# Shifted sections of a scheduled list, and gate columns in four column groups

**Trace summary.** One profiled execution on the slowest core, in us unless ns is written; L12 is line 12 of the kernel. 1 busy time (PEld: TensorE's weight loads), 2 busy tenths in 40 slices (PEclk: granted clock), 3 DMA queues, 4 the chain that ended last, 5 costly groups with the idle time before them and its releaser, 6 DMA issues.

```text
span 872.2 us, 14981 instructions; the slowest of 8 cores (865.3 to 872.2 us)
## 1 busy us (share of the span) xinstructions
PE 812.2 (93%) x4791; PEld 403.7 (46%) x4791; DVE 416.1 (48%) x799; ACT 367.4 (42%) x731; POOL 215.1 (25%) x242
## 2 busy tenths in 40 slices
PE   1399879899999999999998999999999999999996
PEld 0244434644455544544444444444444444444474
DVE  1135938888678577854311354223343233333143
ACT  4257646765577647442222143431333412340131
POOL 5012523447346433521240310011000111001110
PEclk9999989989999999999999999999999999999999
DMA  9999764555679897999979420321003200021021
GB/s 157 182 159 200 130 134 87 134 156 146 194 171 206 181 207 159 140 241 194 212 154 173 130 99 1 121 98 49 25 0 122 98 36 37 1 95 50 26 74 50
DMA packets 72213, 105.31 MB, mean 121 GB/s; under 512 B 2964, under 2 KB 58076, under 8 KB 72136
## 3 DMA queue, kind: packets, MB, share of 16 engines
q0 software_dynamic: 39200, 40.96, 32.7%
q1 hardware_dynamic: 32936, 63.39, 21.9%
HBM read 120.71 MB, written 22.49 MB: 164 GB/s over the span
## 4 chain that ended last, share of the span: by engine, by line
PE 84%; DMA 10%; issue 2%; POOL 1%; DVE 1%; ACT 1%; another core or an unknown queue 0%; DVEq 0%; SPq 0%; ACTq 0%; POOLq 0%
PE ps L505 82%; DMA W<-w_in 5%; DMA W<-w_down 3%; PE ps L516 2%; DMA x<-xp 1%; DMA tmpo<-b_ada 1%; DVE csb L556 1%; POOL W L576 0%; POOL nb L545 0%; POOL xr L576 0%; ACT nb L535 0%; POOL mx L576 0%; DVE SS L545 0%; DVE kd L545 0%
## 5 line engine op out<-in xcount | busy, mean ns | idle before, releaser
L505 PE MATMUL ps<-h,W 128*128 128x512 bf16 (+1 forms) x2048 | 415.3, 361 | 3.7 <-DMA W<-w_in 1.5
L505 PEld LDWEIGHTS ps<-h,W 128*128 128x128 bf16 x2048 | 188.1, 98 | 209.2 <-issue 11.7
L505 PE MATMUL ps<-W,uT 128*128 128x512 bf16 (+1 forms) x1120 | 237.5, 373 | 2.2 <-DMA W<-w_down 2.2
L545 POOL TENSOR_TENSOR x<-x,tmpo 128x512 f32<-128x512 f32 x66 | 84.9, 1288 | 419.8 <-DVE tmpo L545 418.6
L535 ACT ACTIVATE sb<-ps 128x512 bf16<-128x512 f32 (+1 forms) x177 | 94.8, 538 | 207.5 <-PE ps L505 197.1
L505 PEld LDWEIGHTS ps<-W,uT 128*128 128x128 bf16 x1120 | 109.1, 98 | 126.1 <-issue 3.1
L545 DVE TENSOR_TENSOR uT<-sb,ps 128x512 bf16<-128x512 bf16 (+1 forms) x160 | 96.7, 608 | 129.6 <-ACT sb L535 124.5
L545 DVE TENSOR_TENSOR tmpo<-ps,G 128x512 f32<-128x512 f32 (+1 forms) x67 | 45.5, 680 | 152.8 <-PE ps L505 139.8
L535 ACT ACTIVATE nb<-x 128x1024 bf16<-128x1024 f32 x46 | 48.4, 1053 | 152.2 <-POOL x L545 61.9
L505 PE MATMUL ps<-W,mx 128*128 128x512 bf16 x256 | 58.6, 379 | 0.9 <-DVE SS L545 0.9
L552 DVE TENSOR_SCALAR h<-ps,modT 128x256 bf16<-128x256 bf16 x128 | 43.7, 403 | 26.7 <-PE ps L516 26.4
(11 more groups left out here) (149 smaller groups left out, 640.6 us busy)
## 6 DMA issues: line engine op xcount, KB each, us to landing
x<-x SPq DMA_DIRECT2D x51, 512.0 KB, 5.2
x<-xp SPq DMA_DIRECT2D x28, 512.0 KB, 6.9
W<-w_up POOLq DMA_DIRECT2D x8, 1024.0 KB, 25.4
W<-w_down POOLq DMA_DIRECT2D x8, 1024.0 KB, 29.3
yp<-x SPq DMA_DIRECT2D x16, 512.0 KB, 2.7
W<-w_in POOLq DMA_DIRECT2D x7, 1024.0 KB, 57.7
XA<-w_ada POOLq DMA_DIRECT2D x6, 1024.0 KB, 14.2
W<-w_ada POOLq DMA_DIRECT2D x4, 1024.0 KB, 13.7
```

The costliest lines, as they stand in the source:

```text
L505: ins = e.matmul(_r(o_), lhsT=_r(l_), rhs=_r(r_), start=st, stop=sp_, skip_group_check=True)
L545: return _c(lambda e: e.tensor_tensor(out=_r(out), in0=_r(in0), in1=_r(in1), op=op), cost)
```

**Timings so far.**

| | before |
|---|---|
| time, median of the runs | 874.11 us |
| time of the profiled execution | 874.09 us |
| its span on the slowest core | 872.2 us |
| spans of the eight cores | 865.3 to 872.2 us |
| granted TensorE clock, mean of a core | 0.990 to 0.994 |
| TensorE matmul busy | 812.2 us, 93% |
| VectorE busy | 416.1 us, 48% |
| ScalarE busy | 367.4 us, 42% |
| GpSimd busy | 215.1 us, 25% |

**Reference program.**

```python
mod = silu(c) @ w_ada + b_ada                  # 6 x 1024: shift, scale, gate of both sub-layers
sh1, sc1, g1, sh2, sc2, g2 = split(mod, 6)
h = rms_norm(x) * (1 + sc1) + sh1
q, f, i, g, gb, gc, hv = split(h @ w_in)
# four heads: S_t = diag(f_t) S_{t-1} + (1 - f_t) outer i_t;  o_t = S_t^T q_t
# 512 channels: y = gb * causal_conv3(gc * hv)
x = x + g1 * (concat[norm(o) * silu(g), y] @ w_out)
h2 = rms_norm(x) * (1 + sc2) + sh2
x = x + g2 * (square(relu(h2 @ w_up)) @ w_down)
y = rms_norm(x) * g_final
```

**Modification.** Each section of the list (norms `n1` to `n3` and `nn`, output stages `m0` to `m3` and `ms`, the sample tile `smp`, mixers `u1` to `u3`, blocks of `w_ada`, loads of `w_up` and `w_down`) gets a bias of its own, which is added to the place of its operations. The gate columns are computed with the conditioning rows padded by zeros to 32 and written to four groups of 32 output partitions, 128 columns each, instead of 17 partitions and 512 columns. The bias rows and the gate rows are moved in four pieces a block.

```diff
+ORDER = {'n1': -60, 'n2': 0, 'n3': -300, 'm0': -40, 'm1': -60, 'm2': 15, 'm3': 100, 'ms': -30, 'smp': 0, 'ada': 60, 'ada4': 15, 'nn': 0, 'up0': 55, 'up1': 60, 'u1': 60, 'u2': 0, 'u3': 60, 'dn': 200}
...
-def f_mm(specs):
+def f_mm(specs, tiles=1):
...
-    return _c(fn, cost)
+    return _c(fn, cost / tiles)
...
-    scT = place("scT", [128, 8, 17], BF16)
+    sc32 = place("scT", [128, 8, 32], BF16); scT = sc32[:, :, 0:17]
...
+    A("dve", f_memset(sc32[:], 0.0), w=["scT"])
...
         row = P.take("tmpo")
-        A("sp", f_dma(row[0:17, :], bada_d[b_ * 512:(b_ + 1) * 512].partition_broadcast(17)), r=names, w=[row], chan="auto")
-        A("pe", f_mm([(bk[0:17, :], scT[:, k, :], t[:, k, :], k == 0, k == 7) for k in range(8)]), r=names + ["scT"], w=[bk])
-        A("dve", f_tt(row[0:17, :], bk[0:17, :], row[0:17, :], ALU.add), r=[bk, row], w=[row])
-        A("sp", f_dma(gate_d[gi][:, half * 512:(half + 1) * 512], row[0:17, :], nbytes=34816), r=[row], w=[f"gate{gi}{half}"], chan="out")
+        parts = [(slice(32 * j, 32 * j + 32), slice(b_ * 512 + j * 128, b_ * 512 + (j + 1) * 128)) for j in range(4)]
+        for j, (p, c) in enumerate(parts):
+            A("sp", f_dma(row[p, 0:128], bada_d[c].partition_broadcast(32)), r=names + [row], w=[f"gb{j}"], chan="auto")
+        A("pe", f_mm([(bk[32 * j:32 * j + 32, 0:128], sc32[:, k, :], t[:, k, j * 128:(j + 1) * 128], k == 0, k == 7)
+                      for k in range(8) for j in range(4)], tiles=2), r=names + ["scT"], w=[bk])
+        A("dve", f_tt(row[:, 128:256], bk[:, 0:128], row[:, 0:128], ALU.add), r=[bk, row] + [f"gb{j}" for j in range(4)], w=[row])
+        for j, (p, c) in enumerate(parts):
+            A("sp", f_dma(gate_d[gi][:, half * 512 + j * 128:half * 512 + (j + 1) * 128], row[32 * j:32 * j + 17, 128:256], nbytes=8704),
+              r=[row], w=[f"gate{gi}{half}{j}"], chan="out")
...
+    @contextmanager
+    def later(name):
+        old = P.bias
+        P.bias = ORDER[name]
+        yield
+        P.bias = old
...
-    mixer(T[0], mid={2: lambda: norm1(T[1].subs, h1, "h1", ["W3"], (0, 1, 2))})
-    for b_ in (4, 5):
-        ada(b_)
+    mixer(T[0], mid={2: lambda: at("n1", norm1, T[1].subs, h1, "h1", ["W3"], (0, 1, 2))})
+    with later("ada4"):
+        for b_ in (4, 5):
+            ada(b_)
...
-    mixer(T[1], mid={0: sample, 1: lambda: norm1(T[2].subs, h0, "h0", ["W6"])})
-    mixed(T[0])
-    mixed(TS)
-    for b_ in (6, 8, 7, 9, 10, 11):
-        ada(b_)
-    mixer(T[2], mid={1: lambda: norm1(T[3].subs, h1, "h1")})
-    mixed(T[1])
+    with later("u1"):
+        mixer(T[1], mid={0: lambda: at("smp", sample), 1: lambda: at("n2", norm1, T[2].subs, h0, "h0", ["W6"])})
+    at("m0", mixed, T[0])
+    at("ms", mixed, TS)
+    with later("ada"):
+        for b_ in (6, 8, 7, 9, 10, 11):
+            ada(b_)
+    with later("u2"):
+        mixer(T[2], mid={1: lambda: at("n3", norm1, T[3].subs, h1, "h1")})
+    at("m1", mixed, T[1])
...
-        wup(i)
-    mixer(T[3], mid={1: lambda: norm2(T[0].subs, h0, "h0")})
+        at("up0", wup, i)
+    with later("u3"):
+        mixer(T[3], mid={1: lambda: at("nn", norm2, T[0].subs, h0, "h0")})
...
-    mixed(T[2], (1, 2, 3), 0)
-    mixed(T[3], (1, 2, 3), 0)
+    at("m2", mixed, T[2], (1, 2, 3), 0)
+    at("m3", mixed, T[3], (1, 2, 3), 0)
...
-            wdn(dh, a)
+            at("dn", wdn, dh, a)
```

More of the change, by code:

```diff
@@ L1 @@
 import math
-from contextlib import ExitStack
+from contextlib import ExitStack, contextmanager
 import numpy as np
@@ L806, in build_program @@
       r=["kd0", "kd1", "cB"], w=[bk])
-    A("act", f_acopy(scT[:], bkb[:, 0:256].rearrange("p (a b) -> p a b", b=32)[:, :, 0:17]), r=[bk], w=["scT"])
+    A("dve", f_memset(sc32[:], 0.0), w=["scT"])
+    A("act", f_acopy(scT, bkb[:, 0:256].rearrange("p (a b) -> p a b", b=32)[:, :, 0:17]), r=[bk], w=["scT"])
     for i in range(2):
@@ L835, in gate_cols @@
         half = b_ % 2
+        gi = 0 if b_ < 6 else 1
         bk = bank()
         row = P.take("tmpo")
-        A("sp", f_dma(row[0:17, :], bada_d[b_ * 512:(b_ + 1) * 512].partition_broadcast(17)), r=names, w=[row], chan="auto")
-        A("pe", f_mm([(bk[0:17, :], scT[:, k, :], t[:, k, :], k == 0, k == 7) for k in range(8)]), r=names + ["scT"], w=[bk])
-        A("dve", f_tt(row[0:17, :], bk[0:17, :], row[0:17, :], ALU.add), r=[bk, row], w=[row])
-        gi = 0 if b_ < 6 else 1
-        A("sp", f_dma(gate_d[gi][:, half * 512:(half + 1) * 512], row[0:17, :], nbytes=34816), r=[row], w=[f"gate{gi}{half}"], chan="out")
+        parts = [(slice(32 * j, 32 * j + 32), slice(b_ * 512 + j * 128, b_ * 512 + (j + 1) * 128)) for j in range(4)]
[7 more added lines that the diff above has]
+              r=[row], w=[f"gate{gi}{half}{j}"], chan="out")
+    gates_of = lambda gi: [f"gate{gi}{half}{j}" for half in range(2) for j in range(4)]
     def gate_rows(gi, dst, dname):
-        A("sp", f_dma(dst, gate_d[gi][0].partition_broadcast(128), nbytes=524288), r=[f"gate{gi}0", f"gate{gi}1"], w=[dname], chan="auto")
+        A("sp", f_dma(dst, gate_d[gi][0].partition_broadcast(128), nbytes=524288), r=gates_of(gi), w=[dname], chan="auto")
     def gate_rows_s(gi, dst, dname):
         A("sp", f_dma(dst, gate_d[gi][1:17].unsqueeze(1).to_broadcast([16, 8, 1024]), nbytes=524288),
-          r=[f"gate{gi}0", f"gate{gi}1"], w=[dname], chan="auto")
+          r=gates_of(gi), w=[dname], chan="auto")
     def norm_rows(src, sname, dst, dname, col, pool):
@@ L1243, in build_program @@
     t, names = ADA[3]
-    A("pe", f_mm([(bk[0:17, :], scT[:, k % 8, :], t[:, k % 8, :], True, True) for k in range(12)]), r=names + ["scT", "mod3"], w=[bk])
+    A("pe", f_mm([(bk[0:32, :], sc32[:, k % 8, :], t[:, k % 8, :], True, True) for k in range(12)]), r=names + ["scT", "mod3"], w=[bk])
     norm1(T[0].subs, h0, "h0")
@@ L1252, in build_program, with at @@
     A("dve", f_copy(ucar[:], bk[:, :].rearrange("p (c t) -> p c t", t=128)[:, :, 0:32]), r=[bk], w=["ucar"])
+    @contextmanager
[4 more added lines that the diff above has]
+        P.bias = old
+    def at(name, f, *a):
+        with later(name):
+            return f(*a)
     def mixer(t, mid=None):
@@ L1275, in sample @@
         conv_state(uco, ["uco"], 32, convs_d.rearrange("s j c -> (s j) c"))
-    mixer(T[1], mid={0: sample, 1: lambda: norm1(T[2].subs, h0, "h0", ["W6"])})
-    mixed(T[0])
-    mixed(TS)
-    for b_ in (6, 8, 7, 9, 10, 11):
-        ada(b_)
-    mixer(T[2], mid={1: lambda: norm1(T[3].subs, h1, "h1")})
-    mixed(T[1])
+    with later("u1"):
[8 more added lines that the diff above has]
+    at("m1", mixed, T[1])
     for i in range(2):
-        wup(i)
-    mixer(T[3], mid={1: lambda: norm2(T[0].subs, h0, "h0")})
+        at("up0", wup, i)
+    with later("u3"):
+        mixer(T[3], mid={1: lambda: at("nn", norm2, T[0].subs, h0, "h0")})
     for i in range(2, 8):
-        wup(i)
+        at("up1", wup, i)
     conv_state(ucarry, [f"ucarry_{c}" for c in range(4)], 2, convp_d[:, :])
```

**Forecast.** The prediction took TensorE to bound the kernel. From 874.1 us it took off 3 us for the gate columns and 4 us for the shifts, giving 867 us, with 856 to 877 us holding it 8 times in 10.

**Outcome.** Change in run time: -0.22%.

| | before | after |
|---|---|---|
| time, median | 874.43 us | 872.70 us |
| ratio after to before | | 0.9978, 95% interval 0.9971 to 0.9985 |
| profiled execution: its time | 874.09 us | 872.41 us |
| span of the slowest core | 872.2 us | 870.9 us |
| spans of the eight cores | 865.3 to 872.2 us | 862.0 to 870.9 us |

The change makes the kernel faster by 0.22%, some 1.9 us.

What follows compares the result with a forecast made beforehand.

Steps and rivals of the forecast that it cites:

- Faster, within 2%: Whole kernel: forecast 867 us from 874.1 us; a time within 2% of before was given chance 0.87.
- TensorE bounds this kernel: Whole kernel: TensorE is busy for 812.17 of 868 us, so at most about 56 us of idle time can go.
- the untouched start: First 54 us: 35.3 us of TensorE idle time while first weights and rows land, which the shifts leave as is.
- The gate columns, 3 us less: Four gate blocks on TensorE, 7.6 us before: between 0.9 us more and 5.5 us less, taken as 3 us less.
- away from TensorE: Gate blocks: four bias loads and four gate stores each, on SyncE's queue, not touching TensorE except where a buffer is held.
- 6.5 us of idle time that the prediction found between 100 and 125 us: TensorE idle in 100:125, one of three stretches totalling 15.6 us, said to end mostly on ScalarE and VectorE chains.
- The shifts, 4 us less: Stretches 54:100, 100:125 and 165:210: shifts recover at most 15.6 us of idle time; a quarter, 4 us, was taken.
- From 210 on, shifts can only keep what is there or break it: From 210 us on: TensorE hardly pauses, so shifts there have no idle time to recover.
- The alternative that the prediction priced at 887 us: Moved sections meet late transfers: two new gaps the size of 100:125, nothing recovered, 13 us more; slower by over 2%: 0.04.

**Why the prediction was right and wrong.**

**The main cause.** The column groups save TensorE 5.1 us (four blocks of 0.56 us in place of 1.83 us), and the time fell by only 1.9 us (ratio 0.9978), because the bias rows of the gate blocks land late and hold two engines that work in order: VectorE at its 0.3 us addition, and GpSimd at its next weight load, which is needlessly listed behind the bias loads. TensorE then waits, on average over the cores 3.6 us near 150 us and 4.1 us near 335 us, and restarts at the lower clock. With both of these waits taken away and every engine's order kept (the bias left out), the kernel took 0.9865 of the time before: 0.9978 - 0.9865 = 1.1%, about 9.9 us, is what these waits cost the changed kernel. The two ratios were measured on two occasions, between which the kernel before itself moved from 874.4 to 878.0 us; by the times as they stand, 872.7 and 866.8 us, it is 5.9 us, and by the gaps and the clock in the traces 8.1 us. With VectorE's wait alone taken away it was 0.9982 and with GpSimd's alone 1.0041, so either wait by itself is enough to hold TensorE.

**Faster, within 2%: right.** The forecast of 867 us, 7 us faster, went too far; the measured 872.7 us lies inside the range of 856 to 877 us, 5.7 us above the forecast. The column groups gave 2 us more than was counted; with the 3 us that was counted it would have come out about even, so that the sign held is in part luck.

**"TensorE bounds this kernel" and the untouched start: right.** TensorE was idle for 34.6 us of the first 54 us after the change (54 less 19.45 us busy on the slowest core), against 35.3 us before.

**The gate columns, 3 us less: right in kind, too small.** The range given was 0.9 us more to 5.5 us less; it came out at 5.1 us less, near the end where four groups run at a time.

**The bias rows "away from TensorE": this step failed.** The prediction counted four loads and four stores a block on SyncE's queue as free, save for a buffer. After the change the slowest core's last gate block issued its first piece at 330.58 us and VectorE's addition ran at 341.00. The replay that fixes the order when the program is built reckons 1.0 us to start, 16 KB at 0.081 MB/us (0.2 us) and 1.2 us to land, 2.4 us in all. That holds for a piece with nothing ahead of it on its queue. So the replay can put the addition, and the next weight load, where they look ready and are not; no run gave the replay the measured times. Before, the last block's bias took as long (issued at 336.47, added at 346.57), but VectorE reached that addition late and stood for only 0.55 us:

```profile
336.47 0.28 SPq L576 DMA_DIRECT2D tmpo<-b_ada  x1
346.57 0.68 DVE L545 TENSOR_TENSOR tmpo<-ps,tmpo 17x512 f32<-17x512 f32 x1 [0.55 <-DMA tmpo<-b_ada]
```

The bias load was slow before too, and at the first gate block it had already cost TensorE a wait, on the slowest core:

```profile
120.35 0.68 DVE L545 TENSOR_TENSOR tmpo<-ps,tmpo 17x512 f32<-17x512 f32 x1 [3.75 <-DMA tmpo<-b_ada]
120.78 0.94 POOL L576 DMA_DIRECT2D W<-w_out  x1 [3.58 <-DMA tmpo<-b_ada]
...
123.02 0.59 PE L505 MATMUL ps<-qd,sb 128*128 128x128 bf16 x4 [3.74 <-ACT sb L569]
```

VectorE and GpSimd both stood for this load (issued at 114.11), and the steps behind them fed `sb`, the copy by ScalarE that TensorE waited for. So 3.7 of the 6.5 us of idle time that the prediction found between 100 and 125 us on this core, and put down in the main to chains of ScalarE and VectorE, hung on a bias load (on the mean core the gap there is 0.9 us). The sign that these loads are not free was in the trace of before. The Trainium skill's fit in "DMA: Bandwidth & Descriptors", section Anatomy of one DMA — SWDGE (gpsimd) path, is 2.0 us plus bytes / 436e3, by which an estimate for 16 KB is also about 2 us; it is made for DMAs that GpSimd issues, and these are SyncE's. The trace differs: the profile gives 5.9 us as the median from issue to landing of the sixteen pieces, beside other transfers.

**The shifts, 4 us less: wrong, by the same step.** The shifts with the old gate columns were slower than before, 1.0036 or 3.1 us. They close the gaps at 165 to 175 us and before the first `w_down` products, gather three gaps near 100 us into one of 3.6 us (3.4 us in all on the mean core before, 4.0 us after), and open one near 150 us. With the shifts alone TensorE's gaps longer than 0.3 us between 54 and 845 us come to 14.2 us on the mean core, against 13.4 us before, and 4.8 us of them are the new gap near 150 us, where GpSimd stood for bias rows. Without it they would be 4.0 us fewer than before, an estimate about as large as what the prediction took; no run has the shifts and the old gate columns without the wait. With the full change the gaps come to 15.0 us. "From 210 on, shifts can only keep what is there or break it" was right, and it broke. The alternative that the prediction priced at 887 us, two new gaps in closed stretches, did come in kind: 4.9 us and 5.7 us on the slowest core. It cost less because the column groups paid for it and older gaps closed.

**What stays open.** From before to after, 5.1 us saved less 1.6 us more gaps and 1.0 us more at half speed (2.1 us at 1.2 GHz) would leave 2.5 us; the mean core's span fell by 1.8 us (868.7 to 866.9). The 0.7 us between is not placed. Why the two halves lose 3.1 and 2.6 us alone and gain together was not taken apart further than the gaps and the clock: shifts alone spent 17.1 us at 1.2 GHz, column groups alone 16.6 us, the full change 13.2 us, before 11.1 us. The gap of 3.6 us near 100 us, which comes with the shifts, was not tested by itself. How much of the lateness of the bias loads comes from their landing, and how much from the names that the blocks share and that hold back their issue, stays open too: with names of their own for each block four cores spanned 861.7 to 865.7 us in place of 866.7 to 870.9 us, but there is no ratio for that kernel.

**What to carry to other kernels.**

When a change makes work on the bounding engine shorter, look up every operand of the operation behind it: here 5.1 us of matmul time hung on small loads that landed 10 us after they were issued. Where a list of reads and writes sets the order, a read that is listed but not made also holds back the next writer of that buffer, on another queue; taking away one wait and seeing nothing change does not clear the cause, for a second queue may wait for the same thing. And a wait of several us on TensorE is to be priced with the clock that follows it.

**What the runs showed of the hardware.**

32 matmuls of 128 columns, spread over four groups of 32 output partitions, took 0.56 us, while 16 matmuls of 128 columns in series took 1.06 us from the first start to the last end; so the groups overlapped. The Trainium skill, "TensorEngine Tiling (Array Packing)", section Key Properties, says that a change of tiling mode drains TensorE. The trace shows no idle time for it: on the six cores with complete records what follows a block starts 0.56 us after it with no gap.

A bias piece of 16 KB, with other transfers under way, took between 2.1 and 9.8 us to land; the kernel's order was built on 2.4 us for a piece with nothing ahead of it.

After its pauses near 150 us (2.6 to 4.9 us long) TensorE ran for a while at 1.2 GHz on all eight cores of the kernel after, and after those near 335 us (up to 6.6 us) on seven. On the slowest core the granted clock was 0.69 in 335:346 and 0.79 in 97:113; it was 1.00 in 315:346 where the pause had been taken away.
